# The border of a gated convolution and its MLP, worked by token halves, with gating on GpSimd and two later units prepared early

## What was changed

Output units 14 and 15 and MLP units 16 and 17 are worked by halves of 256 tokens: first half of 14 and 15, second half of 14 and 15 with the first half's channel sums in between, then the MLP units' first half with the second half's sums in between, then their second half. Evictions, squares, sums, norms, update, scaling, shifting and splitting go by halves too. The modulation columns stand after units 12 and 13, and no filler is left. The product Y times root (`gated`) goes from VectorE to GpSimd. Apart from this, conformer units 0 and 1 (`RAWX`, `WHX`, `WLX`) are loaded and split inside the feed-forward before, in buffers of their own; units 2 and 3 take the places of units 1 and 2. Semaphores that were done with are used again.

```diff
 TensorE
-            for u in range(12, 16):
+            for u in (12, 13):
                 product(u, u % 2, HH, HL, 8, s_h, 0)
-            last_squares(ST_Y0, S1_BANK)
...
-            keep_busy(1, 2)
-            mod_columns(24, 32, last=False)
-            keep_busy(1, 2)
+                if u == 12:
...
+                    mod_columns(24, 32, last=False)
             mod_columns(32, 40)
-            keep_busy(2, 2)
+            for u in (14, 15):
+                pe.wait_ge(s_ev, u - 1)
+                for k in range(8):
+                    mm = tokens_product(u, 0, k, HH, HL)
+                mm.then_inc(t_mm, 1)
+            for u in (14, 15):
+                pe.wait_ge(t_ev, T_EV + 2 * u - 26)
+                for k in range(8):
+                    if (u, k) == (14, 4):
+                        pe.wait_ge(s_ac, 6)
+                        pe.wait_ge(s_sm, 18)
+                        sums_of_half(0)
+                    if (u, k) == (14, 6):
+                        pairs_of_half(0)
+                    mm = tokens_product(u, 1, k, HH, HL)
+                mm.then_inc(s_mm, 1)
+            def mlp_half(u, half, k):
+                pe.wait_ge(*((t_x, T_X + k + 1) if half == 0 else (s_x, 8 + k + 1)))
+                return tokens_product(u, half, k, XH, XL)
+            def first_mlp_units():
+                pe.wait_ge(s_ev, U_MLP - 1)
+                for k in range(4):
+                    mlp_half(U_MLP, 0, k)
+                sums_of_half(1)
+                pairs_of_half(1)
+                pe.wait_ge(s_ev, U_MLP)
+                for k in range(4):
+                    mlp_half(U_MLP + 1, 0, k)
+                for k in range(4, 8):
+                    for j in range(2):
+                        mlp_half(U_MLP + j, 0, k)
+                for first, last, units in ((0, 5, (0, 1)), (5, 8, (0,)), (5, 8, (1,))):
+                    for k in range(first, last):
+                        for j in units:
+                            mm = mlp_half(U_MLP + j, 1, k)
+                    if last == 8:
+                        mm.then_inc(s_mm, 1)
 VectorE
+            def next_chunk(c, half):
+                dve.wait_ge(*((t_h, T_H + c + 1) if half == 0 else (sp_h, 8 + c + 1)))
+                tt(XL[:, c, tokens(half)], TF[:, c % 2, tokens(half)], XH[:, c, tokens(half)].bitcast(F32), ALU.subtract
+                   ).then_inc(*((t_x, 1) if half == 0 else (s_x, 1)))
+                if c + 2 < DC:
+                    updated(c + 2, half)
+                    scaled(c + 2, half)
+            evict_half(14, 0)
+            add_half_square(4, 0)
+            add_half_square(5, 0)
+            evict_half(15, 0)
+            add_last_pairs(0)
+            second_sum(0)
+            evict_half(14, 1)
+            updated(0, 0)
+            updated(1, 0)
+            scaled(0, 0)
+            scaled(1, 0)
+            lo_half(U_MLP, 0, 0)
+            next_chunk(0, 0)
+            lo_half(U_MLP, 0, 1)
+            add_half_square(4, 1)
+            add_half_square(5, 1)
+            next_chunk(1, 0)
+            evict_half(15, 1)
+            next_chunk(2, 0)
+            add_last_pairs(1)
+            lo_half(U_MLP + 1, 1, 0)
+            next_chunk(3, 0)
+            lo_half(U_MLP + 1, 1, 1)
+            next_chunk(4, 0)
+            second_sum(1)
+            next_chunk(5, 0)
+            next_chunk(6, 0)
+            updated(0, 1)
+            updated(1, 1)
+            scaled(0, 1)
+            scaled(1, 1)
+            next_chunk(7, 0)
             for c in range(DC):
-                dve.wait_ge(sp_h, 8 + c + 1)
...
+                next_chunk(c, 1)
 GpSimd
+            def gated(c, half):
+                y = Y[:, c, tokens(half)]
+                pool.tensor_tensor(y, y, R[:, tokens(half)], ALU.mult).then_inc(*((t_pn, 1) if half == 0 else (s_pn, 1)))
+            add_front(4)
+            add_front(5)
+            pool.wait_ge(t_x23, T_X23 + 2)
+            pool.wait_ge(t_r, T_R + 1)
+            for c in range(3):
+                gated(c, 0)
+            add_back(4)
+            add_back(5)
+            for c in range(3, DC):
+                gated(c, 0)
+            pool.wait_ge(x_23, 2)
+            pool.wait_ge(s_r, ST_Y0 + 1)
+            for c in range(DC):
+                gated(c, 1)
 ScalarE
+            for n in (4, 6):
+                square_half(n, 0)
+                square_half(n + 1, 0)
+                gate_half(n, 0)
+                gate_half(n + 1, 0)
+            first_rms(0)
+            second_rms(0)
+            hi_half(U_MLP, 0, 0)
+            square_half(4, 1)
+            square_half(5, 1)
+            hi_half(U_MLP, 0, 1)
+            shift_half(0, 0)
+            gate_half(4, 1)
+            gate_half(5, 1)
+            shift_half(1, 0)
+            square_half(6, 1)
+            square_half(7, 1)
+            gate_half(6, 1)
+            gate_half(7, 1)
             hi_half(U_MLP + 1, 1, 0)
+            shift_half(2, 0)
             hi_half(U_MLP + 1, 1, 1)
+            shift_half(3, 0)
+            first_rms(1)
+            shift_half(4, 0)
+            shift_half(5, 0)
+            second_rms(1)
+            shift_half(6, 0)
+            shift_half(7, 0)
+            for c in range(DC):
+                shift_half(c, 1)
 Early conformer units: ScalarE and VectorE, after the groups of the feed-forward of layer 0
+                            for k in (slice(0, 4), slice(4, 8)):
+                                act.activation(WHX[n][:, k, :], RAWX[:, k, :], ACT.Copy).then_inc(s_fh, 1)
...
+                                tt(WLX[n][:, k, :], RAWX[:, k, :], WHX[n][:, k, :].bitcast(F32), ALU.subtract
+                                   ).then_inc(s_fl, 1)
 VectorE, at the start of the conformer
-            lo_half(U_PW1 + 1, 1, 0)
-            lo_half(U_PW1 + 1, 1, 1)
+            lo_half(U_PW1 + 2, 0, 0)
+            lo_half(U_PW1 + 2, 0, 1)
...
-                if n < DC - 1:
+                if n == 0:
+                    lo_half(U_PW1 + 3, 1, 0)
+                    lo_half(U_PW1 + 3, 1, 1)
+                elif 2 <= n < DC - 1:
                     lo_half(U_PW1 + n + 2, j, 0)
                     lo_half(U_PW1 + n + 2, j, 1)
```

More of the change, by code:

```diff
@@ L324, in gated_square, with gated_half, cross_half @@
             return MACC[:, 2 * T + n % 2 * T:3 * T + n % 2 * T]
+        def gated_half(n, half):
+            return MACC[:, 2 * T + n % 2 * T + half * TH:2 * T + n % 2 * T + half * TH + TH]
+        def cross_half(n, half):
+            return ZP[:, n % 2, 1 + half * TH:1 + half * TH + TH]
         def cross_product(n):
@@ L487, in _, with first_conf_unit @@
             load_head(7)
+            pw1, pw2 = wview("odd_w_pw1_2"), wview("odd_w_pw2_2")
+            pw1 = pw1.rearrange("p k (h n) -> p k h n", h=2)
+            def first_conf_unit(n):
+                if n == 0:
+                    sp.wait_ge(s_mm, U_EOUT + 4)
+                else:
+                    sp.wait_ge(s_fl, 3)
+                for h in range(2):
+                    sp.dma_start(RAWX[:, :, h * P:h * P + P], pw1[:, :, h, n * P:n * P + P]).then_inc(s_fw, 16)
             def feed_forward(layer):
@@ L495, in feed_forward @@
                         load(it * 2 + (u + 1), 1, up, it * UW + (F2 + first * UW))
+                    if layer == 0 and first < 8:
+                        first_conf_unit(first // 4)
                     u += 2 * steps
@@ L502, in _ @@
             feed_forward(0)
-            pw1, pw2 = wview("odd_w_pw1_2"), wview("odd_w_pw2_2")
-            pw1 = pw1.rearrange("p k (h n) -> p k h n", h=2)
-            for n in range(DC):
+            for n in range(2, DC):
                 sp.wait_ge(s_lo, halves(U_PW1 + n - 2, 2))
@@ L549, in _ @@
                 pool.tensor_tensor(SHP[:, 0:half, :], SHP[:, 0:half, :], SHP[:, half:2 * half, :], ALU.add).then_inc(s_sh, 1)
-            for n in range(1, 6):
+            for n in range(1, 4):
                 pool.wait_ge(x_p, n + 1)
@@ L743, in split_half_pair, with early_hi @@
                                    ).then_inc(sp_h, 1)
+            def early_hi(n, half):
+                u, j = U_PW1 + n, n % 2
+                act.wait_ge(s_mm, u - 3)
+                act.wait_ge(s_raw[j], u * 8 - (16, 8)[j])
+                act.wait_ge(s_gate[j], (n - j) * 8 + 16)
+                a, b = (0, 4) if half == 0 else (4, 8)
+                act.activation(WH[:, j, a:b, :], RAW[:, j, a:b, :], ACT.Copy).then_inc(s_hi, 1)
             def split_unscaled(stat, c, gain, k):
@@ L802, in _, with square_half @@
                     act.activation(gated_square(n), Y[:, n, :], ACT.Square, scale=sc_(S_MG0 + n)).then_inc(x_q, 1)
+            def square_half(n, half):
+                if half == 0:
+                    act.wait_ge(t_ev, T_EV + n - 3)
+                    act.wait_ge(*((s_sqa, n + sum_steps(ST_Y0)) if n < 6 else (t_sqa, T_SQA + n - 5)))
+                else:
+                    act.wait_ge(s_xu, 8 * ST_Y0 + n + 1)
```

(163 more changed lines are left out.)

110 lines of the change are left out of this document (66 added, 44 removed).

## The computation

```python
# first block: short gated convolution, then a squared-ReLU MLP
y = short_gated_conv(modulate(rmsnorm(h, g_pre), mod[0], mod[1]), sc_w_in, sc_conv, sc_w_out)
h = h + mod[2] * rmsnorm(y, g_post)
f = squared_relu_mlp(modulate(rmsnorm(h, g_pre_ff), mod[3], mod[4]), mlp_w_in, mlp_w_out)
h = h + mod[5] * rmsnorm(f, g_post_ff)
...
# second block, odd layer: conformer convolution (31 taps), after the even layer's feed-forward
a, g = split(h @ w_pw1); u = causal_dwconv(a * sigmoid(g), dw_w, dw_b)
```

## Where the time went without the edit

| | us |
|---|---|
| median of three runs (1706.41 to 1706.50) | 1706.46 |
| the profiled execution | 1705.78 |
| its span in the trace | 1704.0 |
| PE busy in the span | 1684.6 |
| DVE busy in the span | 1095.3 |
| ACT busy in the span | 692.0 |
| POOL (GpSimd) busy in the span | 162.1 |

### Its profile

The page is one execution under the profiler, slowest core; times in us unless marked ns, Lnnn a source line. Parts: engine busy times, 40 slices in busy tenths (PEclk is TensorE's granted clock), DMA queues, the critical chain, the costliest instruction groups (busy, mean ns, idle before and its releaser), DMA issues.

```text
span 1704.0 us, 21691 instructions
## 1 busy us (share of the span) xinstructions
PE 1684.6 (99%) x7761; PEld 1378.0 (81%) x7761; DVE 1095.3 (64%) x1674; ACT 692.0 (41%) x992; POOL 162.1 (10%) x160
## 2 busy tenths in 40 slices
PE   8999999999999999999999999999999999999999
PEld 7888878888888788888888888887756888888888
DVE  6799885353535586755653663679998666366374
ACT  4322362232323336644432432457666443243243
POOL 1000400000000042100000000005881000000000
PEclk9999999999999999999999999999999999999999
DMA  8676413323333133403233322232211333323222
GB/s 282 222 238 218 130 57 124 99 99 99 117 99 99 50 99 100 126 26 99 98 99 99 98 99 98 79 94 77 73 50 50 99 98 99 99 98 99 78 83 87
DMA packets 184994, 180.46 MB, mean 106 GB/s; under 512 B 3888, under 2 KB 182324, under 8 KB 184924
## 3 DMA queue, kind: packets, MB, share of 16 engines
q1 hardware_dynamic: 184924, 179.54, 33.3%
HBM read 173.15 MB, written 2.10 MB: 103 GB/s over the span
## 4 chain that ended last, share of the span: by engine, by line
PE 88%; DVE 7%; issue 2%; ACT 1%; POOL 1%; DVEq 0%; POOLq 0%; DMA 0%; SPq 0%; ACTq 0%
PE PSUM L1806 23%; PE PSUM L1808 23%; PE PSUM L1807 23%; DVE PSUM L1738 3%; POOL CP L620 1%; DVE WL L1119 1%; PE PSUM L2187 1%; PE PSUM L2219 1%; PE PSUM L2220 1%; PE PSUM L2218 1%; PE PSUM L1838 1%; PE PSUM L1896 1%; PE PSUM L1840 1%; PE PSUM L1839 1%; PE PSUM L2251 1%
## 5 line engine op out<-in xcount | busy, mean ns | idle before, releaser
L660 ACT ACTIVATE WH<-RAW 128x1024 fp32r<-128x1024 f32 x274 | 281.7, 1052 | 719.5 <-PE PSUM L1808 681.2
L1806 PE MATMUL PSUM<-XH,WH 128*128 128x512 f32 x1152 | 449.9, 391 | 0.0
L1808 PE MATMUL PSUM<-XH,WL 128*128 128x512 f32 x1152 | 448.7, 389 | 0.0
L1807 PE MATMUL PSUM<-XL,WH 128*128 128x512 f32 x1152 | 448.7, 389 | 0.0
L1119 DVE TENSOR_TENSOR WL<-RAW,WH 128x1024 fp32r<-128x1024 f32 x274 | 336.4, 1250 | 7.9 <-ACT WH L660 7.7
L1806 PEld LDWEIGHTS PSUM<-XH,WH 128*128 128x128 f32 x1152 | 216.4, 188 | 45.4 <-issue 0.7
L1807 PEld LDWEIGHTS PSUM<-XL,WH 128*128 128x128 f32 x1152 | 216.4, 188 | 45.3 <-issue 0.7
L1808 PEld LDWEIGHTS PSUM<-XH,WL 128*128 128x128 f32 x1152 | 216.4, 188 | 44.9
L1806 PE MATMUL PSUM<-HH,WH 128*128 128x512 f32 x632 | 246.9, 391 | 0.4
L1808 PE MATMUL PSUM<-HH,WL 128*128 128x512 f32 x632 | 246.2, 390 | 0.0
L1807 PE MATMUL PSUM<-HL,WH 128*128 128x512 f32 x632 | 246.2, 389 | 0.0
(11 more groups left out here) (386 smaller groups left out, 2045.8 us busy)
## 6 DMA issues: line engine op xcount, KB each, us to landing
RAW<-in_ffn_w_up SPq DMA_DIRECT2D x44, 1024.0 KB, 5.1
ARAW<-in_ada_w SPq DMA_DIRECT2D x24, 1024.0 KB, 5.3
RAW<-in_mlp_w_in SPq DMA_DIRECT2D x16, 1024.0 KB, 5.3
RAW<-in_mlp_w_out SPq DMA_DIRECT2D x16, 1024.0 KB, 4.9
RAW<-in_ffn_w_down SPq DMA_DIRECT2D x16, 1024.0 KB, 5.0
RAW<-in_sc_w_in SPq DMA_DIRECT2D x9, 1024.0 KB, 5.1
RAW<-in_even_w_in SPq DMA_DIRECT2D x8, 1024.0 KB, 5.6
RAW<-in_odd_w_pw SPq DMA_DIRECT2D x16, 512.0 KB, 5.3
```

The costliest lines, as they stand in the source:

```text
L660: act.activation(WH[:, j, a:b, :], RAW[:, j, a:b, :], ACT.Copy).then_inc(s_hi, 1)
L1806: pe.matmul(o, wh, mh[:, k, :], start=(k == 0), stop=False)
L1807: pe.matmul(o, wh, ml[:, k, :], start=False, stop=False)
L1808: mm = pe.matmul(o, wl, mh[:, k, :], start=False, stop=(k == kn - 1))
```

## A guess before measuring

The prediction took TensorE to set the time at the border, with VectorE's split work making it wait. Border +3, GpSimd beside VectorE +4 and conformer -2 us gave 1711 us, likely 1703 to 1718.

## Timing with the edit

Run time went up by 0.75%.

The changed kernel takes 1718.82 us (1718.42 to 1719.35), the kernel before beside it 1706.43 us: ratio 1.0075, 95% interval 1.0062 to 1.0087, 12.4 us slower. Its profiled execution took 1719.35 us with a span of 1717.6 us, 13.6 us longer than before (the medians differ by 12.4 us). The time is just outside the forecast range of 1703 to 1718 us.

A forecast was written before the change was run, and what follows sets the result against it.

The forecast's parts named there:

- VectorE would leave TensorE waiting: Border from output units to MLP: VectorE's split operations make TensorE wait about 6 us; less fillers saved, some 3 us later.
- the 3 us: Border's net lengthening: TensorE waits about 6 us for VectorE, less the fillers saved.
- the wait: Border: 16.3 us of VectorE work against TensorE's about 7 us output and 3 us MLP products, so about 6 us waiting.
- the saving: Border: fillers dropped from TensorE and replaced by half-width products of real units, giving back about 3 us.
- TensorE sets the time, and its fillers are what can be gained: Border, last output unit to first MLP product: TensorE busy, partly with filler; removal worth 2 to 4 us without new waits.
- GpSimd beside VectorE would cost 2 to 5 us: Border: GpSimd running throughout slows VectorE's weight split from 1.22 to 2.2 us, adding 2 to 5 us.
- The conformer would give back 2 us: Conformer, VectorE 15.90 of 16.00 us busy: preparing two units ahead removes one split (2 x 1.22 us), about 2 us back.

## Looking back

### Why the prediction had the direction and missed the size

The main cause of the 12.4 us is that TensorE, which had been kept busy by fillers, now starves for the first token half's chunks (128 channels each of the MLP's input): 12.8 us of waits for their low parts, which VectorE makes, where the kernel before had 0.4 us, in a border that grew by 16.0 us. The chunks come late for two reasons that runs have priced. VectorE and ScalarE work through in-order queues in which second-half work stands ahead of first-half chunks: with the first half's chunks put ahead in both queues the kernel took 1713.78 us, 5.0 us less. And VectorE is slowed by the gating on GpSimd beside it: with that gating cut to 8 of 256 tokens, the rest of Y left without its root, the kernel took 1714.32 us, 4.5 us less. With both it took 1708.29 us. The early conformer units pull the other way by 2.2 us: alone they took 1703.95 us, so the border by itself costs 14.9 us.

**VectorE would leave TensorE waiting, which was to make the border 3 us longer: the right mechanism, and the step that failed.** With the gating on GpSimd all but removed, which the forecast priced apart, the border still cost 10.4 us (1714.32 against 1703.95). Two terms of the 3 us were wrong.

The first is the wait. The sum put 16.3 us between the second sum of the first half and the low part of the fourth chunk, and a wait of about 6 us. Without the gating it took 19.5 us, and the waits for the second to the fourth chunk came to 9.0 us (22.1 and 10.7 us in the changed kernel). The count of operations was right, but it took VectorE as never standing still, and it stopped at the fourth chunk. VectorE stood 2.2 us for ScalarE's high part of the third chunk, which ScalarE held back behind squares that needed a VectorE eviction standing behind the second chunk in VectorE's queue. Further on, ScalarE stood 7.4 us (in the changed kernel) for channel sums of the second half that TensorE reached only behind the fourth chunk, and a later chunk of the first half cost TensorE 1.9 us more. The same operations with the first half ahead, still without the gating, took 6.0 us less (1708.29 against 1714.32): of the 10.4 us, that much is order.

The second is the saving. The fillers were to give back about 3 us, and TensorE's busy time rose instead, from 59.36 to 62.05 us between the last two output units and the first whole-width MLP unit. One reason was left out of the sum: half-width matmuls follow each other at 0.12 us where full ones take 0.227 us, so a unit of 96 halves takes 11.5 instead of 10.9 us, 0.6 us for each of four units. Another follows from the waits: at half clock the second half's sums take twice as long. With order and gating both mended the busy time was 59.06 us.

**TensorE sets the time, and its fillers are what can be gained: wrong for the fillers.** TensorE was busy 59.36 of 59.71 us, but the fillers covered a wait. With the early conformer units alone, the border as before, the same last fillers ran at full clock and were 1.5 us shorter (1.96 against 3.48 us). From the first channel sum to the first whole-width MLP unit it took 37.64 us all the same, against 37.67 us: TensorE stood idle instead, for 1.63 us against 0.35 us. The 3.48 us that the forecast took for four fillers are two filler matmuls, two rows each, at half clock.

**GpSimd beside VectorE would cost 2 to 5 us: right.** Half operations took 0.8 to 0.95 us beside it and 0.42 us alone, and with the gating cut to 8 columns the kernel was 4.5 us faster. It isn't a loss against the alternative, though: with the gating back on VectorE the kernel took 1719.02 us, the same. The Trainium skill says in "SBUF — State Buffer" (SBUF: two separate sides) that a VectorE operation with two SBUF inputs and a GpSimd operation that reads SBUF lock each other out for a whole instruction. The trace agrees on which operations suffer: one with a PSUM input kept its 0.42 us while the next, from SBUF alone, took 0.77 us, and 0.42 us with the gating back on VectorE. The Trainium skill's page "Perfetto Trace Analysis" (Optimizing Scalar/DVE Operations) warns that moving work between these two engines might not help, and that is what the equal times show.

**The clock was not in the sum.** Within the first wait of 5.0 us the granted clock fell, and it was 0.50 from 225 to 240 us; the second half's sums, 0.43 us each at full clock, took 0.86 us. With fillers in the waits the clock stayed at 1.00 and the kernel took 1717.13 us, so this is worth 1.7 us: a consequence of the waits, not the main cause.

**The conformer would give back 2 us: right.** The early units alone took 1703.95 us against 1706.18 us, 2.2 us. VectorE is nearly always busy there, and one unit's split (2.36 us) left its queue: behind the second unit's eviction the taps begin at once. That the loads and splits disturb nothing in the feed-forward shows in the marks, which keep 16.0 to 16.1 us from the border to the first conformer product.

The forecast of 1711 us thus had the GpSimd and conformer terms right; its miss of some 8 us lies almost wholly in the border's 3 us, which came out as 10.4.

**What stays open.** With order and gating both mended the kernel was still 4.3 us slower than with the early units alone. It has 4.6 us of waits for chunks and the half-width products in it, and VectorE still runs beside GpSimd's additions (0.97 us for a half operation there). How much of the 4.3 us goes to each, and whether a different order of TensorE's products would hide it, was not tried.

### What to carry to other kernels

Before a border is worked by halves, add up what the engine that feeds it must do per half, in the order of its queue, and set it against what the fed engine has to do in that time: two halves of an operation cost more than the whole (0.34 us from one start to the next for a half, 0.60 us for the whole, of the same operation), so an engine that was in step with full chunks can fall behind with half ones. In an in-order queue, put every operation on the first half's path ahead of the second half's, and look for the places where an engine stands on a result that another engine produces later in its own queue. Work moved from VectorE to GpSimd need not be a relief where both read SBUF: measure it, the times here were equal. And before fillers are counted as a gain, ask what the engine would wait for without them.

### What the runs showed of the hardware

A VectorE operation with both inputs in SBUF was slowed about twofold by GpSimd (0.42 to 0.77 us and more), one with an input in PSUM was not (0.42 us). In the changed kernel TensorE's granted clock was 1.00 before a wait of 5.0 us for one chunk, 0.50 (1.2 GHz) from 225 to 240 us, through the rest of that wait and two shorter ones, and 0.85 in the next five microseconds; with 13 fillers in the waits it was 1.00 throughout. But a busy TensorE is no warrant: in the kernel before it was 0.50 from 224 to 226 us, behind modulation columns and fillers with no wait among them, and 1.00 at the same place in the run with the early conformer units alone.
